# GpSimd issues the v gather of each slot before the u gather of the slot

## The chip, the cores and the metric

The kernel runs on one core of a Trainium2 chip. The metric is the device time of one execution in microseconds (us), read as the median of several runs. The profile is of one execution on that core.

## The reference, cut to what matters

The reference is one decoder layer for 1024 prompt tokens and 32 sample tokens of width 1024. Adaptive norms, one combined projection, differential attention and a gated mixing branch come first. The last part, a retrieval layer over 16384 experts, is where the change lies:

```python
q = (xb @ w_q).reshape(blk, PEER_HEADS, 2, PEER_DHALF)      # 8 heads, two halves
s1, i1 = lax.top_k(s[:, :, 0], PEER_TOPK)                   # 16 of 128 keys in each half
s2, i2 = lax.top_k(s[:, :, 1], PEER_TOPK)
top_s, sel = lax.top_k(cand, PEER_TOPK)                     # 16 of the 256 sums: 128 experts a token
g = jax.nn.softmax(top_s, axis=-1)
a = jnp.einsum('td,thkd->thk', xb, u_tab[idx])              # row u of each expert, dotted with the token
wgt = g * jax.nn.gelu(a, approximate=False)
return jnp.einsum('thk,thkd->td', wgt, v_tab[idx])          # rows v of the experts, weighted and added
```

So each token reads 128 rows of u and 128 rows of v, each of 1024 float32 values, at places that depend on the data.

## The kernel before

Three phases run one after the other: adaln_phase, projection_phase and tail_phase. The change is in tail_phase. That phase first does the attention of the sample tokens together with the first prompt tiles (the list FRONT), and from about 1490 us on the expert stage. The rest of the prompt's attention and mixing (the list BACK) runs beside the expert stage as background work, set by a timetable (AT_TICK for TensorE, ScalarE and SP, AT_SLOT for VectorE).

The expert stage works on tiles: tiles 0 to 7 are of 128 prompt tokens, tile 8 is the 32 sample tokens. A "u gather" (u_rows, L971) reads, for slot s of tile t, one expert row for each of 128 tokens into one of 8 buffers of u_rows: 128 rows of 4 KB. A "v gather" (v_rows, L981) reads for one token its 128 expert rows, one a partition, into one of 8 buffers of v_rows. Both are indirect DMAs that GpSimd issues. The loop of GpSimd for tile t (L1042 to L1048) issues the u gathers of tile t and the v gathers of tile t-1 in turn. A tile has 128 of each. In the loop of t = 8 there are 32 u gathers (the sample tokens are packed in groups of four slots) and 128 v gathers, one u gather to four v gathers; in that of t = 9 there are 32 v gathers. From tile 7's v rows on, the v ring has 12 buffers, since four of the u buffers are free.

The order of each engine is written out by hand, and semaphores join them:

- GpSimd waits in u_rows for the indices (L966; in tile 8 for the packed ones, s_pk) and for the dot that used the buffer 8 u gathers ago (L969). In v_rows it waits for the turned indices (L977) and, through s_v (L980), for TensorE to have added the group of four rows that held the buffer.
- VectorE does for slot s of tile t: dot (L1877), which needs the u gather s landed. Behind the dot of slot 1 comes weights(t-1, last) (L1888), behind the dot of slot 4 comes result(t-2) (L1895, L1897; in tile 8 behind slot 1), behind others a step of the selection of the next tile's experts and the background work. Between two tiles it copies the turned indices (L1869), and before tile 8 it packs the sample's (L1903, L1904).
- TensorE does for tick k of tile t: background work, in tick 0 the turn of the weights (L1290), and add_rows(t-1, 4k) (L1307), which takes four v rows into the sum ps_y in 16 matmuls. The first add_rows of a tile also waits until result has read ps_y (s_gy). ScalarE puts the turned weights into w_columns (L1473).

"v 8 of tile t" below is the v gather with i = 8 in GpSimd's loop for t, so it is of tile t-1's tokens. Its buffer is the one of v 0, and it waits until add_rows for v 0 to v 3 is done.

Of the kernel before, what the change touches and what calls it, by code (L numbers as in the profile page):

```python
# [517 lines left out]
def tail_phase(nc, g):  # L518
# [78 lines left out]
    for step in FRONT + [step for steps, _, _ in BACK for step in steps]:  # L597
        for key in units(*step):
            if step[0] == "satt":
                n = len(place) - main  # L600
                place[key] = (BANKS + n % SBANKS, n // SBANKS)
                last_in[n % SBANKS] = key
            else:
                place[key] = (main % BANKS, main // BANKS)
                main += 1
# [21 lines left out]
    def v_place(n):  # L627

        if n < VLAST:
            return 0, n % RV, n // RV + 1, n + 1 - RV  # L630
        lap, m = divmod(n - VLAST, VE)
        if m < RV:
            return 0, m, VLAST // RV + lap + 1, (n + 1 - VE if lap else VLAST - RV + m + 1)
        return 1, UE + m - RV, ULAST // RU + lap + 1, (n + 1 - VE if lap else ULAST - RU + UE + m - RV + 1)
# [4 lines left out]
    def token(t, i):  # L639

        return (i % GP4) * (NV[t] // GP4) + i // GP4

    with ExitStack() as ctx:
# [125 lines left out]
        with nc.Block() as block:  # L769
# [192 lines left out]
            def _(pool):  # L962
                def u_rows(t, s):
                    n = U0[t] + s
                    if s == 0:
                        pool.wait_ge(s_idx if t < PT else s_pk, t + 1 if t < PT else 2 * QS)  # L966
                    slot, _, used = u_place(n)
                    if n >= RU:
                        pool.wait_ge(s_u, used)  # L969
                    col = idx[:, t % 2, s:s + 1] if t < PT else idx_s[:, s:s + 1]  # L970
                    pool.indirect_dma_start(ur[:, slot, :], None, g.peer_u,  # L971
                                            bass.IndirectOffsetOnAxis(ap=col, axis=0)).then_inc(s_ur[slot], 16)

                def v_rows(t, i):
                    n, k = V0[t] + i, token(t, i)
                    if i == 0:
                        pool.wait_ge(s_itc, t + 1)  # L977
                    other, slot, lap, used = v_place(n)
                    if n >= RV:
                        pool.wait_ge(s_u if other and lap == ULAST // RU + 1 else s_v, used)  # L980
                    pool.indirect_dma_start((ur if other else vr)[:, slot, :], None, g.peer_v,  # L981
                                            bass.IndirectOffsetOnAxis(ap=idxT[:, t % 3, k:k + 1], axis=0)).then_inc(
                                                (s_ur if other else s_vr)[slot], 16)
# [58 lines left out]
                for t in range(TILES + 1):  # L1042
                    nu, nv = NU[t] if t <= PT else 0, NV[t - 1] if t else 0
                    for i in range(max(nu, nv)):
                        if t <= PT and i % (P // nu) == 0 and i * nu // P < nu:
                            u_rows(t, i * nu // P)
                        if i < nv:
                            v_rows(t - 1, i)  # L1048

            @block.tensor  # L1050
            def _(pe):
# [1016 lines left out]
```

## Time and profile before

| | us |
|---|---|
| median of 3 runs | 4654.85 |
| lowest and highest run | 4640.61, 4658.42 |
| the profiled execution | 4671.97 |
| its span, first to last instruction | 4670.3 |
| granted TensorE clock, mean | 0.77 of full |
| expert stage, first u gather to the end | 1492.5 to 4670.3 |

Start with the page: the share of each engine, then the slices, which show where the DMA engines are full. The chain of work that ended last says which engine's lines set the end. The list of waits then says what that engine waited for, and the timeline shows each such wait among its neighbours. In a row of the timeline the bracket gives how long the engine stood idle before the instruction and what released it; "issue" means that it waited for nothing that the profile shows.

### The profile page before, as it was taken

The numbers are of one execution on the slowest core, as the hardware profiler recorded it, in microseconds if no ns is written. First come the engines' busy times: TensorE is split into PE (matmuls) and PEld (weight loads), VectorE is DVE, ScalarE is ACT, GpSimd is POOL, SyncE is SP. The second block draws the span as 40 slices with busy tenths as digits, with TensorE's granted clock in tenths as the row PEclk, the third lists the DMA queues.
The fourth block names the chain that finished last, engine by engine and source line by source line (L and its number), as shares of the span: only waits on it lengthen the run. The fifth ranks groups of instructions, "written<-read, shape, count | busy, mean of one in ns | idle before, by whom it ended". The sixth has DMA issues, their size and how long they took to land.

```text
span 4670.3 us, 46877 instructions
## 1 busy us (share of the span) xinstructions
PE 2941.9 (63%) x16545; PEld 1779.0 (38%) x16545; DVE 2569.1 (55%) x5693; ACT 586.4 (13%) x1207; POOL 2670.9 (57%) x2513
## 2 busy tenths in 40 slices
PE   2899999896882675877365644555534344633354
PEld 1677777564772562434143322322301112300010
DVE  2466633333115896997675448467467556556411
ACT  1111133322111012333000100000000000000000
POOL 2223222233322567877676668667677777777776
PEclk7899999877986786788687776777767665565666
DMA  7322321789974999999999999999999999999999
GB/s 270 123 98 95 125 78 62 251 304 349 351 268 178 368 377 411 383 366 394 419 407 420 419 417 361 408 418 418 412 383 416 405 415 390 400 414 380 352 412 358
DMA packets 468719, 1550.14 MB, mean 332 GB/s; under 512 B 51638, under 2 KB 108407, under 8 KB 453084
## 3 DMA queue, kind: packets, MB, share of 16 engines
q0 software_dynamic: 351376, 1271.99, 69.3%
q1 hardware_dynamic: 116268, 262.92, 14.8%
q10 hardware_dynamic: 864, 12.58, 0.7%
q8 instruction: 113, 1.85, 0.2%
q14 instruction: 98, 0.80, 0.0%
HBM read 1482.18 MB, written 65.23 MB: 331 GB/s over the span
## 4 chain that ended last, share of the span: by engine, by line
POOL 32%; DMA 19%; PE 14%; issue 11%; DVE 5%; POOLq 1%; ACT 0%; SPq 0%; DVEq 0%; ACTq 0%
POOL v_rows L981 16%; POOL u_rows L971 15%; DMA v_rows<-in_peer_v,expertsT 14%; PE ps_y L1307 5%; DMA u_rows<-in_peer_u,experts 3%; PE ps_bank L1166 2%; DVE u_rows L1877 2%; DMA v_rows<-in_cache_v 2%; PE ps_bank L1160 2%; PE ps_bank L1084 1%; PE ps_y L1265 1%; PE ps_bank L1087 1%; POOL u_rows L981 1%; PE ps_y L1224 1%; DMA u_rows<-in_peer_v,expertsT 0%
## 5 line engine op out<-in xcount | busy, mean ns | idle before, releaser
L1877 DVE CUSTOM_DVE_ANT_0 u_rows<-u_rows,h_rows 128x1024 f32<-128x1024 f32 x1056 | 1292.7, 1225 | 1075.5 <-DMA u_rows<-in_peer_u,experts 903.6
L1307 PE MATMUL ps_y<-v_rows,w_columns 128*32 128x512 f32 x4016 | 806.6, 944 | 1310.2 <-DMA v_rows<-in_peer_v,expertsT 1275.4
L971 POOL DMA_INDIRECT u_rows<-in_peer_u,experts x1024 | 1114.0, 1088 | 448.4 <-issue 296.3
L981 POOL DMA_INDIRECT v_rows<-in_peer_v,expertsT x1004 | 1090.9, 1087 | 466.2 <-issue 280.2
L1307 PEld LDWEIGHTS ps_y<-v_rows,w_columns 128*32 128x32 f32 x4016 | 161.7, 147 | 1812.2 <-issue 1810.6
L374 PE MATMUL ps_z<-w_in_high,hT_high 128*128 128x512 f32 (+1 forms) x1008 | 398.9, 396 | 1.5 <-ACTq L383 1.5
L374 PE MATMUL ps_z<-w_in_high,hT_low 128*128 128x512 f32 (+1 forms) x1008 | 397.5, 394 | 0.0
L374 PE MATMUL ps_z<-w_in_low,hT_high 128*128 128x512 f32 (+1 forms) x1008 | 396.1, 393 | 0.0
L349 POOL CAST w_in_high<-w_in_buf 128x4096 fp32r<-128x4096 f32 x13 | 46.8, 3602 | 456.8 <-PE ps_z L374 427.5
L1166 PE MATMUL ps_bank<-turned_a,weights 128*128 128x256 f32 (+1 forms) x1280 | 282.6, 383 | 0.9 <-ACT turned_a L1330 0.9
L1160 PE MATMUL ps_bank<-weights,turned_a 128*128 128x256 f32 (+1 forms) x1152 | 268.9, 394 | 1.8 <-ACT turned_a L1330 1.8
L1166 PEld LDWEIGHTS ps_bank<-turned_a,weights 128*128 128x128 f32 x1280 | 243.8, 213 | 59.7 <-issue 32.9
L1160 PEld LDWEIGHTS ps_bank<-weights,turned_a 128*128 128x128 f32 (+1 forms) x1152 | 215.6, 189 | 75.9 <-issue 37.7
L423 DVE TENSOR_TENSOR z_square<-z_raw 128x512 f32<-128x512 f32 (+1 forms) x54 | 82.4, 1525 | 240.2 <-ACT z_raw L390 235.6
L374 PEld LDWEIGHTS ps_z<-w_in_low,hT_high 128*128 128x128 f32 (+1 forms) x1008 | 181.3, 180 | 53.3
L374 PEld LDWEIGHTS ps_z<-w_in_high,hT_low 128*128 128x128 f32 (+1 forms) x1008 | 180.8, 179 | 54.1
L374 PEld LDWEIGHTS ps_z<-w_in_high,hT_high 128*128 128x128 f32 (+1 forms) x1008 | 180.7, 179 | 53.6 <-ACTq L383 1.7
L1455 ACT ACTIVATE gelu_now<-a_now 128x16 f32<-128x16 f32 x66 | 14.2, 215 | 1352.1 <-DVE a_now L1877 1351.9
L1084 PE MATMUL ps_bank<-kT,qT 64*128 64x512 f32 (+3 forms) x384 | 181.0, 582 | 4.2 <-DVE att_rows L1555 2.5
L1002 POOL DMA_DIRECT2D v_rows<-in_cache_v x128 | 67.9, 531 | 191.9 <-issue 191.0
L995 POOL DMA_DIRECT2D u_rows<-in_cache_kT x128 | 68.2, 532 | 168.9 <-issue 165.9
L1362 ACT ACTIVATE prob<-ps_bank,exp_bias 128x512 f32<-128x512 f32 (+2 forms) x192 | 110.4, 578 | 301.9 <-DVE exp_bias L1523 217.9
(244 smaller groups left out, 3626.8 us busy)
## 6 DMA issues: line engine op xcount, KB each, us to landing
u_rows<-in_cache_kT POOLq DMA_DIRECT2D x128, 512.0 KB, 5.8
v_rows<-in_cache_v POOLq DMA_DIRECT2D x128, 512.0 KB, 6.1
weights<-in_peer_w_q SPq DMA_DIRECT2D x40, 1024.0 KB, 7.7
w_in_buf<-in_w_in POOLq DMA_DIRECT2D x14, 2048.0 KB, 9.4
scratch_z<-z_out SPq DMA_DIRECT2D x112, 256.0 KB, 2.0
weights<-in_w_att_out SPq DMA_DIRECT2D x20, 1024.0 KB, 18.3
weights<-in_w_gm_out SPq DMA_DIRECT2D x20, 1024.0 KB, 8.1
weights<-in_w_out SPq DMA_DIRECT2D x20, 1024.0 KB, 8.1
```

The lines of the kernel that those rows point to most:

```text
L374: last = nc.tensor.matmul(ps_z[0:r, n % RING, :], hT[lhs][:, k, t * P:t * P + r], w[rhs][:, b, k, :], start=k == 0 and (lhs, rhs) == (0, 0 ...
L423: link(nc.vector.tensor_tensor(sq[0:r, :], zs[0:r, j, :], zs[0:r, j, :], ALU.mult))
L971: pool.indirect_dma_start(ur[:, slot, :], None, g.peer_u, bass.IndirectOffsetOnAxis(ap=col, axis=0)).then_inc(s_ur[slot], 16)
L981: pool.indirect_dma_start((ur if other else vr)[:, slot, :], None, g.peer_v, bass.IndirectOffsetOnAxis(ap=idxT[:, t % 3, k:k + 1], axis=0) ...
L995: pool.dma_start(skT[:, n % KP, e], g.cache_kT[bass.ds(page, 1)].rearrange("a p h c -> (a p) h c")).then_inc(s_sk[n % KP], 16)
L1002: pool.dma_start(svr[:, n % VP, :], g.cache_vp[bass.ds(page, 1)].rearrange("a p c -> (a p) c")).then_inc(s_svp[n % VP], 16)
L1084: last = nc.tensor.matmul(dst[:, 0:wd], qT[half, par, i * P:(i + 1) * P], kT[half, par, c * CB:c * CB + wd], start=True, stop=not edge)
L1160: last = nc.tensor.matmul(dst[0:r, i * QB:(i + 1) * QB], lT[:, k, i * P:i * P + r], wr[:, slot, k, :], start=k == 0, stop=k == KD - 1)
L1166: last = nc.tensor.matmul(dst[:, jj * QB:jj * QB + n], wr[:, slot, k, jj * P:(jj + 1) * P], A[:, k, 0:n], start=k == 0, stop=k == KD - 1)
L1307: last = nc.tensor.matmul(ps_y[32 * j:32 * (j + 1), b:b + CB], wcol[:, base:base + 32], (ur if four[j][0] else vr)[:, four[j][1], b:b + CB ...
L1362: takes(nc.scalar.activation(prob[:, m, c * CB:c * CB + wd], bank(("s", p, n, m, c))[:, 0:wd], ACT.Exp, bias=nbias[:, b, m:m + 1], scale=S ...
L1877: nc.vector.tensor_tensor_reduce(ur[:, slot, :], ur[:, slot, :], hrow[:, t % 2, :], 1.0, 0.0, ALU.mult, ALU.add, a[:, s:s + 1]).then_inc(s ...
```

## The change

In GpSimd's loop the v gather of index i is issued before the u gather of the slot, not after it. Nothing else is different: the same gathers, buffers, semaphores and waits.

```diff
                 for t in range(TILES + 1):
                     nu, nv = NU[t] if t <= PT else 0, NV[t - 1] if t else 0
                     for i in range(max(nu, nv)):
+                        if i < nv:
+                            v_rows(t - 1, i)
                         if t <= PT and i % (P // nu) == 0 and i * nu // P < nu:
                             u_rows(t, i * nu // P)
-                        if i < nv:
-                            v_rows(t - 1, i)
```

## Rows read from the trace of the kernel before

**Rows 1.** The page: busy shares of the engines, and GB/s in 40 slices.
```profile
PE 2941.9 (63%) x16545; PEld 1779.0 (38%) x16545; DVE 2569.1 (55%) x5693; ACT 586.4 (13%) x1207; POOL 2670.9 (57%) x2513
...
GB/s 270 123 98 95 125 78 62 251 304 349 351 268 178 368 377 411 383 366 394 419 407 420 419 417 361 408 418 418 412 383 416 405 415 390 400 414 380 352 412 358
```

**Rows 2.** The page: chain that ended last, its shares by engine.
```profile
POOL 32%; DMA 19%; PE 14%; issue 11%; DVE 5%; POOLq 1%; ACT 0%; SPq 0%; DVEq 0%; ACTq 0%
```

**Rows 3.** The page's groups of both gathers (busy, mean ns), then one line's durations (min/median/max).
```profile
L971 POOL DMA_INDIRECT u_rows<-in_peer_u,experts x1024 | 1114.0, 1088 | 448.4 <-issue 296.3
L981 POOL DMA_INDIRECT v_rows<-in_peer_v,expertsT x1004 | 1090.9, 1087 | 466.2 <-issue 280.2
...
L981 POOL DMA_INDIRECT v_rows<-in_peer_v,expertsT x1004: 942/948/3027, 1746.7 to 4653.9; - x168
```

**Rows 4.** Waits of GpSimd: us in total, times, longest.
```profile
POOL v_rows L981 <- PE ps_y L1307: 184.1, 96, 13.2
...
POOL u_rows L971 <- DVE a_now L1877: 69.7, 57, 2.8
```

**Rows 5.** Waits of TensorE from 1745 to 4602 us, same columns.
```profile
PE ps_y L1307 <- DVE y_gated L1895: 34.8, 7, 9.0
...
PE ps_turned L1290 <- DVE w_now L1888: 25.8, 4, 15.6
```

**Rows 6.** Timeline at the start of tile 3: start us, us, engine, line.
```profile
2523.14 0.95 POOL L971 DMA_INDIRECT u_rows<-in_peer_u,experts  x1 [0.30 <-issue]
...
2533.14 1.23 DVE L1877 CUSTOM_DVE_ANT_0 u_rows<-u_rows,h_rows 128x1024 f32<-128x1024 f32 x1 [0.92 <-DMA u_rows<-in_peer_u,experts]
...
2534.30 1.22 DVE L1895 TENSOR_TENSOR y_gated<-ps_y,gate 128x1024 f32<-128x1024 f32 x1
...
2535.77 3.32 PE L1307 MATMUL ps_y<-v_rows,w_columns 128*32 128x512 f32 x16 [5.02 <-DVE y_gated L1895]
...
2539.37 0.94 POOL L981 DMA_INDIRECT v_rows<-in_peer_v,expertsT  x1 [2.93 <-PE ps_y L1307]
```

**Rows 7.** Timeline at the starts of tiles 1, 2, 4 and 7.
```profile
1765.47 3.22 PE L1307 MATMUL ps_y<-v_rows,w_columns 128*32 128x512 f32 x16 [6.89 <-DMA v_rows<-in_peer_v,expertsT]
...
2152.95 0.95 POOL L981 DMA_INDIRECT v_rows<-in_peer_v,expertsT  x1 [0.75 <-PE ps_y L1307]
...
2942.81 0.95 POOL L981 DMA_INDIRECT v_rows<-in_peer_v,expertsT  x1 [4.48 <-PE ps_y L1307]
...
4062.27 3.41 PE L1307 MATMUL ps_y<-v_rows,w_columns 128*32 128x512 f32 x16 [3.44 <-DVE y_gated L1895]
...
4066.79 0.95 POOL L981 DMA_INDIRECT v_rows<-in_peer_v,expertsT  x1 [0.30 <-issue]
```

**Rows 8.** Timeline at the turn from tile 7 to tile 8.
```profile
4388.76 1.67 POOL L981 DMA_INDIRECT v_rows<-in_peer_v,expertsT  x1 [0.30 <-issue]
...
4395.41 3.64 PE L1307 MATMUL ps_y<-v_rows,w_columns 128*32 128x512 f32 x16 [7.78 <-DMA v_rows<-in_peer_v,expertsT]
...
4400.82 0.95 POOL L971 DMA_INDIRECT u_rows<-in_peer_u,experts_sample  x1 [10.39 <-DVE gates_sample L1904]
...
4416.26 5.62 PE L1307 MATMUL ps_y<-v_rows,w_columns 128*32 128x512 f32 x32 [0.85 <-DVE y_gated L1895]
...
4422.59 0.95 POOL L981 DMA_INDIRECT v_rows<-in_peer_v,expertsT  x1 [0.30 <-issue]
```

**Rows 9.** Timeline near the end: when tile 8's weights can be used.
```profile
4620.19 1.92 PE L1307 MATMUL ps_y<-u_rows,w_columns 128*32 128x512 f32 x16 [1.64 <-DVE y_gated L1895]
```

**Rows 10.** Tiles 4 and 7 by window; last columns: granted clock, DMA share, GB/s.
```profile
2916.00:3297.00 381.00, 212.30 (x1046) 121.06 (x1042) 227.65 (x524) 20.08 (x40) 267.76 (x256) 0.75 1.02 415
4040.00:4401.00 361.00, 128.39 (x579) 31.16 (x571) 217.50 (x499) 6.55 (x19) 268.35 (x257) 0.60 0.99 383
```

**Rows 11.** From issue to landing of the v gathers, in tile 4, then tile 7.
```profile
DMA to landing us min/median/max: 5.0/10.2/17.8
...
DMA to landing us min/median/max: 5.4/6.3/12.2
```

## The prediction

> **What bounds the kernel now.** I read the page first. GpSimd is busy for 57% of the span, and from slice 15 on the DMA engines move some 350 to 420 GB/s [rows 1]. The chain that ended last is mostly GpSimd, in the two gather lines, and the landing of v rows [rows 2]. So the stage to read is the expert stage, from the first u gather to the end, about 3180 of 4670 us, and in it the question is what GpSimd waits for.
>
> One gather takes 0.948 us of GpSimd (median) and 0.30 us pass before the next can start, so the undisturbed pitch is 1.25 us [rows 3]. There are 2112 gathers (9 tiles: 8 of 128+128, one of 32+32), so 2112 x 1.25 = 2640 us of the stage is plain issuing. The means, 1.088 and 1.087 us, are 0.14 us above the median; over 2112 gathers that is some 295 us of stretched issues [rows 3]. The rest is waiting: 184 us for TensorE to free v buffers, in 96 waits, and 70 us for VectorE to free u buffers [rows 4]. I looked at the u waits by tile: all 57 for a dot lie in tile 0, where there are no v gathers. From tile 1 on only the v ring stops GpSimd, apart from one 10.39 us wait for the packed sample indices.
>
> **What the swap does to the queue.** Within tiles 1 to 7 the queue is u v u v both ways. What changes is which v stands beside which u: v i goes from position 2i+1 to 2i and u i from 2i to 2i+1. Distances within each ring stay as they are, 16 issues from a gather to the one that reuses its buffer. So the steady waits of either ring cost nothing more or less by themselves. What changes is every chain that begins at a u gather and ends at a v gather: it has two issues (2 x 1.25 = 2.5 us) less to hide in. A chain from a v gather to a u gather has 2.5 us more. The gathers pass no other queue; SP's transfers keep their semaphores.
>
> **Where a u gather holds up a v gather.** TensorE's waits in the stage say it: apart from landings, it waited 34.8 us in 7 waits for y_gated and 25.8 us in 4 for w_now, which it needs once a tile each, and hardly at all for anything else of VectorE [rows 5]. So only the tile starts couple. The chain of tile t from 2 to 7: the gather of u 4 lands, VectorE does dot 4, then result(t-2) (L1895, queued behind dot 4) empties ps_y, TensorE may start the first add_rows of the new tile, and v 8 may take the buffers of v 0. In tile 3: u 4 issued 2523.14, dot 2533.14, L1895 2534.30, TensorE 2535.77, end 2539.09, v 8 at 2539.37 after 2.93 us idle [rows 6]. Between u 4 and v 8 lie 9 issues before and 7 after, so v 8 reaches its wait 2.5 us earlier while the chain from u 4 is unchanged. The wait grows by 2.5 us.
>
> The same wait stands at v 8 of tiles 2, 4, 5 and 6: idle 0.75 us in tile 2, 4.48 in tile 4 [rows 7], the other two between them, of which 0.30 is the ordinary gap. Each of these five tiles pays the full 2.5 us: 5 x 2.5 = +12.5 us. In tile 7 TensorE ends at 4062.27 + 3.41 = 4065.68 and v 8 starts at 4066.79, so 1.11 - 0.30 = 0.8 us of cover is there: +1.7 us [rows 7]. Tile 1 has no result before it; its first add_rows stood 6.89 us for the v rows themselves, until 1765.47, behind all else it needs [rows 7]: 0.
>
> **The turn to tile 8.** There u has one gather to four v, and the v ring has 12 buffers; result(6) hangs on dot 1, v 12 on the first add_rows. From u 1 to v 12 there are 11 issues before, 9 after. TensorE's double piece starts at 4416.26; the first of its two groups ends by about 4416.26 + 3.64 = 4419.9; v 12 starts at 4422.59, a cover of 2.4 us [rows 8]. Cost about 0.1 us. A gain stands against it: the first u gather of tile 8 waits for the packed indices, and that wait ends a chain that starts at the last v gather of tile 7's loop: issued 4388.76, added 4395.41, indices turned, packed, u at 4400.82 [rows 8], 12.1 us. Now that v gather is followed directly by the u gather. After the swap, one u gather and the first v gather of the next tile lie inside these 12.1 us: two issues hidden, -2.5 us. The u chain beside it is shorter: 1.25 us for the later issue, 6.3 us for a landing [rows 11], 1.23 for a dot [rows 6], and the packing, so it doesn't take over.
>
> **The end.** The last 32 gathers are v alone both ways. The u gather before the last is one issue later against the v gathers, but what the first add_rows of tile 8's tokens waited for last was y_gated, at 4620.19 [rows 9], and that hangs on tile 7's last v rows. Cost 0.
>
> **Sum.** 12.5 + 1.7 + 0.1 - 2.5 = 11.8 us; with the mean pitch of 1.39 us (0.14 of stretch) for the two issues instead of 1.25 it is 13.5. Bounds: nothing is lost if each tile's extra wait is given back by a shorter later wait (then -2.5 to 0); +20 if the chain from u 4 also gets longer by a us a tile. I take 12, since it is nearest to the rows of five tiles. The profiled execution took 4672 us, 0.4% above the median of the three runs, 4654.85, so the sum reads 4672 to 4684 there. On the median, less a little for giving back: **4666 us**.
>
> **Rivals.** (a) *The DMA engines are the bound and the wait is given back.* In tile 4 they moved 415 GB/s with landings of 10.2 us median, in tile 7, with little background traffic, 383 GB/s and 6.3 us [rows 10, 11]. So a backlog of some 4 us, three gathers, stands in tile 4; a stop of GpSimd of 2.5 us more doesn't idle the engines, and the shorter landings after it would shorten the waits at v 12 to v 28. Against it: GpSimd can't issue faster than 1.25 us a gather afterwards, and tile 7, with its free engines, has the same pitch. The busy share of the DMA engines decides nothing, being 1.02 and 0.99. If it holds in tiles 2 to 6 only 1.7 + 0.1 - 2.5 remains: 4654 us. The Trainium skill (DMA: Bandwidth & Descriptors, "Where 436 GB/s comes from") puts the ceiling of the ports at 435 GB/s. By that rule tile 4 runs at 95% of it, which speaks for this rival, and the sum would be near zero; tile 7's rate doesn't bear it out. (b) *Slower.* The late first group pushes the background work behind it: TensorE owes products of 7 us between groups, VectorE's select steps sit behind L1895, and v 12 and v 16 wait too. It decides if the group after the first ends later than 10 us (8 issues) after it. Each of six tiles would pay about 2.5 us twice more: 11.8 + 30 = +42, or half of that if only three tiles do; 4680 to 4697 us. Against it: v 12 moves with v 8, so TensorE has its old distance. (c) *Faster.* The stretched issues, 295 us, depend on what VectorE does at the time; if the swap puts a tenth of them off that, it is -30 us, 4637 us with the cost above. For it: the stretch is the largest loss that isn't plain issuing. Against it: the queue is still alternating and the dots still follow the landing of u by the same time, so phase to phase nothing moves. (d) *The swap does nothing:* it is a shift by one issue, and all tile starts hide it: 4655 us. Against it stand the waits at v 8.
>
> **How the numbers follow.** Forecast 0.50 (own range 4658 to 4676), (a) and (d) together 0.27, (b) 0.15, (c) 0.08. I count a difference beyond 0.5% (23 us, about what a measurement of this kernel can tell from no change) as faster or slower. The forecast, (a) and (d) are all within it. Slower: (b) mostly and a little of the forecast's upper end, 0.16. Faster: 0.07. Within: 0.77. The range leaves out most of (c) and the upper part of (b): 4644 to 4688.
>
> **What would show it.** In the changed kernel's trace: v 8's idle time about 3.2, 5.4 and 7.0 us in tiles 2, 3 and 4 and 5 to 6 in tiles 5 and 6, still released by TensorE, with y_gated ahead of it; in tile 7 about 2 us; TensorE's total for y_gated up from 34.8 by about 15 us, since the last v rows of the old tile come earlier and u 4 later. GpSimd's total wait for TensorE up from 184 by some 14 us. The wait before tile 8's first u gather about 7.9 instead of 10.39. A total for TensorE up by much less, or landings in tiles 2 to 6 shorter, would speak for (a); waits also at v 12 and v 16 for (b); a mean issue under 1.08 us for (c). The forecast is wrong if dot 4 is not what result(t-2) waits for, or if the random late landings of single v gathers (up to 13 us a wait [rows 4]) fall otherwise by more than the effect.

## The result, and the profile after

| | before | v first |
|---|---|---|
| median | 4651.74 us (22 runs) | 4662.15 us (22 runs) |
| lowest, highest | 4631.83, 4666.45 | 4646.87, 4676.61 |
| the profiled execution | 4670.3 us span | 4651.2 us span |
| first u gather | 1492.49 us | 1472.42 us |
| ratio | 1 | 1.0025, 95% interval 1.0015 to 1.0036 |

The change costs 10 us, a quarter of a percent. It is inside the 0.5% that I called "within", and it is not nothing: the interval leaves out 1. A second measurement, below, gave 19 us, with an interval that overlaps this one.

The two profiled executions say the opposite, 4651.2 against 4670.3 us, and this is the first thing to read rightly. Here are lines from the page of v first: the rate in 40 slices and the two gather groups. (Its chain that ended last has the shares of [rows 2] within one point.)

```profile
GB/s 276 121 96 102 118 78 62 251 324 370 343 254 203 384 386 411 365 356 389 419 410 401 419 419 364 401 420 417 398 391 419 399 417 389 406 414 395 358 420 365
...
L971 POOL DMA_INDIRECT u_rows<-in_peer_u,experts x1024 | 1104.2, 1078 | 452.6 <-issue 295.6
L981 POOL DMA_INDIRECT v_rows<-in_peer_v,expertsT x1004 | 1087.7, 1083 | 481.4 <-issue 274.8
```

The first gather went out 20 us earlier than in the profile of before, and no edit lies ahead of it. From the first gather to the end there are 3178.8 us after and 3177.8 before. So this pair shows no gain; all of its 19 us lie ahead of the stage. And inside the stage the mean issue is 1078 and 1083 ns against 1088 and 1087 [rows 3]. The stretch over the 0.948 us, summed over all 2112 gathers, is 271 us here and 287 before, and 308 in a second profile of the same v first kernel (its means are 1098 and 1100). It differs by 37 us between two executions of one program. A single profile can't show an effect of 10 us in the span; it can show where a wait stands.

The waits do show it. GpSimd's in v first, then TensorE's in the stage (total us, times, longest):

```profile
POOL v_rows L981 <- PE ps_y L1307: 204.1, 101, 12.5
...
POOL u_rows L971 <- DVE a_now L1877: 74.2, 59, 4.0
```

```profile
PE ps_y L1307 <- DVE y_gated L1895: 46.6, 7, 10.4
PE ps_turned L1290 <- DVE w_now L1888: 33.8, 4, 15.8
```

GpSimd's wait for freed v buffers is 20 us longer than in [rows 4], TensorE's for y_gated 12 us longer than in [rows 5]. The place is the one forecast. Start of tile 3 in v first, to be laid beside [rows 6] (u 4 was issued at 2506.90):

```profile
2521.24 1.23 DVE L1877 CUSTOM_DVE_ANT_0 u_rows<-u_rows,h_rows 128x1024 f32<-128x1024 f32 x1 [3.49 <-DMA u_rows<-in_peer_u,experts]
...
2522.39 1.22 DVE L1895 TENSOR_TENSOR y_gated<-ps_y,gate 128x1024 f32<-128x1024 f32 x1
...
2523.86 3.64 PE L1307 MATMUL ps_y<-v_rows,w_columns 128*32 128x512 f32 x16 [10.38 <-DVE y_gated L1895]
...
2527.80 1.18 POOL L981 DMA_INDIRECT v_rows<-in_peer_v,expertsT  x1 [11.69 <-PE ps_y L1307]
```

Now v 8 of tiles 2, 4, 5, 6 and 7, to be laid beside [rows 7]; then the turn to tile 8, beside [rows 8]:

```profile
2138.70 0.94 POOL L981 DMA_INDIRECT v_rows<-in_peer_v,expertsT  x1 [4.48 <-PE ps_y L1307]
...
2932.84 0.94 POOL L981 DMA_INDIRECT v_rows<-in_peer_v,expertsT  x1 [6.91 <-PE ps_y L1307]
...
3317.54 1.99 POOL L981 DMA_INDIRECT v_rows<-in_peer_v,expertsT  x1 [5.73 <-PE ps_y L1307]
...
3686.50 0.95 POOL L981 DMA_INDIRECT v_rows<-in_peer_v,expertsT  x1 [4.48 <-PE ps_y L1307]
...
4059.16 0.94 POOL L981 DMA_INDIRECT v_rows<-in_peer_v,expertsT  x1 [4.39 <-PE ps_y L1307]
...
4387.17 0.94 POOL L971 DMA_INDIRECT u_rows<-in_peer_u,experts_sample  x1 [7.23 <-DVE gates_sample L1904]
...
4406.75 1.65 POOL L981 DMA_INDIRECT v_rows<-in_peer_v,expertsT  x1 [0.85 <-PE ps_y L1307]
```

Read the brackets: every v 8 now stands for TensorE, even that of tile 7, which went straight through before. The wait ahead of tile 8's first u gather fell from 10.39 to 7.23 us. In v first a u gather stands too, in the middle of tile 4, which none did before (that gather, u 45, had 0.30 us there; v 44 had stood for 7.93 us, against 2.85 now):

```profile
3048.91 1.69 POOL L971 DMA_INDIRECT u_rows<-in_peer_u,experts  x1 [3.98 <-DVE a_now L1877]
```

For the experiments I use one number of each kernel: the idle time ahead of v 8 less the gap of 0.30 us, summed over tiles 1 to 7, with v 12 in the place of v 8 in tile 8. Call it **W8**. It is 12.7 us before and 36.4 us with v first. The idle time ahead of all other v gathers, counted in the same way, went from 152.6 to 144.8 us; I call it the other v waits.

### The profile page after: what moved, and what is told of

It is laid out like the page before. It is cut to its first block, busy times and chain, and to the rows that moved or that the text cites. A ratio compares the mean times of both kernels' runs of the same rounds, so it can differ in the third digit from the quotient of the medians.

```text
span 4651.2 us, 46877 instructions
## 1 busy us (share of the span) xinstructions
PE 2923.7 (63%) x16545; PEld 1764.3 (38%) x16545; DVE 2571.1 (55%) x5693; ACT 584.4 (13%) x1207; POOL 2653.9 (57%) x2513
## 4 chain that ended last, share of the span: by engine, by line
POOL 31%; DMA 20%; PE 14%; issue 11%; DVE 6%; POOLq 1%; ACT 0%; SPq 0%; DVEq 0%; ACTq 0%
POOL v_rows L981 15%; DMA v_rows<-in_peer_v,expertsT 15%; POOL u_rows L971 14%; PE ps_y L1307 5%; DMA u_rows<-in_peer_u,experts 2%; DVE u_rows L1877 2%; PE ps_bank L1160 2%; DMA v_rows<-in_cache_v 2%; PE ps_bank L1084 1%; PE ps_bank L1166 1%; POOL u_rows L981 1%; PE ps_y L1265 1%; PE ps_bank L1087 1%; PE ps_y L1224 0%; DMA u_rows<-in_peer_v,expertsT 0%
## 5 line engine op out<-in xcount | busy, mean ns | idle before, releaser
L971 POOL DMA_INDIRECT u_rows<-in_peer_u,experts x1024 | 1104.2, 1078 | 452.6 <-issue 295.6
L981 POOL DMA_INDIRECT v_rows<-in_peer_v,expertsT x1004 | 1087.7, 1083 | 481.4 <-issue 274.8
L995 POOL DMA_DIRECT2D u_rows<-in_cache_kT x128 | 67.8, 530 | 155.7 <-issue 152.6
```

Source lines behind the costliest of these rows:

```text
L971: pool.indirect_dma_start(ur[:, slot, :], None, g.peer_u, bass.IndirectOffsetOnAxis(ap=col, axis=0)).then_inc(s_ur[slot], 16)
L995: pool.dma_start(skT[:, n % KP, e], g.cache_kT[bass.ds(page, 1)].rearrange("a p h c -> (a p) h c")).then_inc(s_sk[n % KP], 16)
```

## The experiments

Theory: the swap costs because a chain that starts at u 4 and ends at v 8 has two issues less to hide in. Rivals: the DMA engines are the bound, and waits are given back; or the cost lies in the rest of the shifted queue. Each ratio is against the kernel before, measured anew with each batch of experiments (its medians were 4646.61 to 4649.31 us), with its 95% interval; it can differ by 0.1% from the quotient of the two medians. Idle times in brackets and at the turn to tile 8 include the gap of 0.30 us; those "less the gap" and the sums do not.

**v first, result behind dot 3.** The queue is that of v first, and the chain starts one u gather earlier.

```diff
-                        if s == (4 if t < PT else 1) and t >= 2:
+                        if s == (3 if t < PT else 1) and t >= 2:
                             result(t - 2)
```

> Edit: the changed kernel, and result(t-2) moved from behind dot 4 to behind dot 3 in tiles 2 to 7. Theory (the cost is the chain from a u gather over result to v 8): the chain now starts at u 3, so it has again 9 issues to v 8, as in the kernel before. The idle time before v 8, summed over tiles 2 to 7, falls from the changed kernel's 36 us to about 13, and the time to that of the kernel before or up to 2.5 us less, for the two issues hidden at the turn to tile 8: ratio 0.999 to 1.000. Rival (the cost comes from elsewhere in the shifted queue, its stretched issues or its landings): ratio stays at 1.0025.

Ratio 0.9992 (0.9981 to 1.0003). W8 is 21.9 us, of which 9.4 lie in tile 3. The cost is gone with the queue still swapped, so the theory holds where it could have fallen. W8 did not come down to 13. Of the 9 us that are left over the kernel before, 6.7 lie in tile 3, to which I return, and 4.0 in tile 2 (4.4 us there, 0.45 before), while tiles 5 and 6 are below the kernel before.

**v first, result behind dot 2.** The same edit with 2 in the place of 3.

> Edit: the changed kernel with result(t-2) behind dot 2: from u 2 to v 8 there are 11 issues, 13.8 us. Theory: v 8's waits are at about 8 to 13 us (tile 3 most of them), the wait ahead of tile 8's first u gather is 7 to 8 us, ratio 0.998 to 0.9995: with result early the swap costs little. Rival (the swap's cost doesn't go through result): 1.0015 or more.

Ratio 0.9997 (0.9976 to 1.0018), a little above the range expected, though its interval covers it; W8 9.4 us, as expected; the wait ahead of tile 8's first u gather 8.4 us. TensorE's wait for y_gated has fallen from 46.6 to 10.8 us:

```profile
PE ps_y L1307 <- DVE y_gated L1895: 10.8, 4, 3.4
```

Tile 2 did not move: v 8 stands 4.5 us there, as with result behind dot 3. Its add_rows no longer waits for y_gated but for w_columns, the turned weights, which ScalarE wrote only behind two background exponentials, and these waited for VectorE:

```profile
2142.23 3.64 PE L1307 MATMUL ps_y<-v_rows,w_columns 128*32 128x512 f32 x16 [8.92 <-ACT w_columns L1473]
```

So in tile 2 another chain ends at v 8, and with result earlier it is the one that ends last.

**u first, result behind dot 2.** The same edit in the kernel before.

> Edit: the kernel before (u first), and result(t-2) behind dot 2 instead of dot 4. Theory: from u 2 to v 8 there are 13 issues, 16.3 us, against a chain of 12.7 to 16.6 us, so the waits at v 8 (12.6 us in all in the kernel before) nearly vanish: about 11 us less, ratio 0.9975. Rival (GpSimd's waits are given back, the DMA engines being the bound): ratio 1.000, with other v waits longer by as much. A second rival: TensorE's last add_rows of the old tile is not ready for dot 2, VectorE waits, and the gain is halved.

Ratio 0.9991 (0.9979 to 1.0003). With result behind dot 2 the two orders measure 0.9997 and 0.9991, so the swap's cost can no longer be told from nothing. W8 fell by 9.2 us to 3.5, of which 3.0 are tile 2, where add_rows again waits for w_columns (v 8 stood 0.45 us there before), but the time fell by a third of the 11 us expected, if at all. The row of v 16 in tile 4 says where part of it went: it stands 6.25 us, and stood 1.6 us in the kernel before.

```profile
2956.67 1.73 POOL L981 DMA_INDIRECT v_rows<-in_peer_v,expertsT  x1 [6.25 <-PE ps_y L1307]
```

At this place giving back is real, and it repeats: in the four kernels in which v 8 of tile 4 does not stand, v 16 stands 5.1 to 7.5 us less the gap, and in the nine in which v 8 stands 3 us or more, it stands at most 1.4. How much comes back in all is less sure. The other v waits went up from 152.6 to 156.7 us, but two profiles of v first differ by 9 us in that sum. The second rival, that VectorE waits at the earlier result, I did not look into.

**v leads by three places.**

```diff
                     for i in range(max(nu, nv)):
-                        if t <= PT and i % (P // nu) == 0 and i * nu // P < nu:
-                            u_rows(t, i * nu // P)
-                        if i < nv:
-                            v_rows(t - 1, i)
+                        for n in range(0 if i == 0 else i + 2, i + 3):
+                            if n < nv:
+                                v_rows(t - 1, n)
+                        if t <= PT and i % (P // nu) == 0 and i * nu // P < nu:
+                            u_rows(t, i * nu // P)
```

> Edit: the v gathers lead the u gathers by three places instead of one (v 0 v 1 v 2 u 0 v 3 u 1 ...). Theory: the chain from u 4 to v 8 has 3 issues where the kernel before has 9, so each of tiles 2 to 6 pays 3 x 2.5 = 7.5 us, tile 7 6.7 us, tile 8 some 5 us, less 3 at the turn: about 45 us, ratio 1.009 to 1.010; all of it idle time before v 8. Rival (given back): ratio under 1.003. Rival (the swap's cost is one of who goes first, not of distance): ratio 1.0025.

Ratio 1.0168 (1.0153 to 1.0184), 78 us instead of 45. W8 is 68.7 us, 56 more than before, which is the theory's share and more. The rest is new: in tile 1 the other v waits are 35.3 us against 6.0, and the tile, from its first gather to that of the next, takes 415.2 us against 383.6. There is no y_gated in tile 1; TensorE waited there for the exponentials. Its largest such wait from 1700 to 2160 us (total, times, longest; line 1097 is L1096 of the kernel before, moved by the edit), which is 0.2 us, once, in the kernel before:

```profile
PE ps_bank L1097 <- ACT prob L1363: 29.4, 13, 3.7
```

So, by the rows, a second chain of the same kind exists: VectorE reaches the background step of its slot only after the dot, ScalarE's exponentials follow it, then TensorE's attention step, and add_rows stands behind that. In all, TensorE waited 45 us for exponentials in tile 1, and 2.4 in the kernel before.

**v leads by three, result behind dot 1.** It tells the two chains apart: both edits above, with `if s == 1 and t >= 2`.

> Edit: v gathers lead by three places, and result(t-2) behind dot 1 instead of dot 4. Theory: the chain from u 1 over result to v 8 has 9 issues again, so the waits at v 8 fall from the 69 us of the lead by three to about 15 to 25 (the weights' turn now follows dot 1 too late for less). What stays of the 1.0168 is what does not go through result: the waits inside tile 1, 35 us there against 6, where TensorE's scores and ScalarE's exponentials wait for VectorE. Expected ratio 1.007 to 1.009. Rival (all of it hangs on result): 1.001. Rival (nothing hangs on result): 1.015 or more.

Ratio 1.0105 (1.0085 to 1.0126), W8 28.8 us, tile 1's other v waits 31.7 us. Moving result took 0.6% off, 29 us. The ratio and W8 are above what I expected; tile 1 kept its 32 us, as it should if it doesn't hang on result. A third of W8, 9.5 us, is v 8 of tile 2, again with add_rows waiting for w_columns. W8 and tile 1 are 16 and 26 us over the kernel before, of 49 us by the ratio (42 between the medians). But outside tile 1 the other v waits are 15 us shorter than before, and what makes up for these I have not traced.

**v first only from i = 16 on**, and **v first only for i under 16, not in tile 8.**

```diff
                     for i in range(max(nu, nv)):
+                        first = i >= 16                 # the other kernel: i < 16 and t < PT
+                        if first and i < nv:
+                            v_rows(t - 1, i)
                         if t <= PT and i % (P // nu) == 0 and i * nu // P < nu:
                             u_rows(t, i * nu // P)
-                        if i < nv:
+                        if not first and i < nv:
                             v_rows(t - 1, i)
```

> Edit: v first only for i of 16 and more, so the first 16 slots of each tile keep the order of the kernel before and some 7/8 of the queue has the new one. Theory: the steady part costs nothing, u 4 to v 8 has its 9 issues: ratio 1.000 within 0.001. Rival (the shift of the whole queue costs: background work of TensorE that hangs on VectorE's slots, or stretched issues): ratio 1.002 or more.

> Edit: v first only for i under 16, in tiles 1 to 7; the rest of the queue and tile 8 keep the order of the kernel before. Theory (the cost is the 7 issues from u 4 to v 8 instead of 9): the waits at v 8 are as long as in the full swap, 30 to 36 us over tiles 2 to 7, although 15/16 of the positions are unchanged, and the gain at the turn to tile 8 is absent (its wait 10 us, not 7): ratio 1.003. Rival (the cost lies in the steady part): v 8 as in the kernel before, ratio 1.000. Open: whether tile 3's extra, 11 us at v 8 in each kernel with v first so far even where only i of 16 and more was swapped, comes with the order at the start or with the order before it. If before it, v 8 of tile 3 is near 5 us here.

From 16 on: ratio 1.0016 (1.0000 to 1.0032), above the 1.000 within 0.001 that I expected; the interval holds the rival's 1.002 as well, so the time does not decide. W8 is 23.6 us, 10.6 of them in tile 3. Without tile 3 it is 13.0 us, against 10.1 before. In this kernel v 15 and v 16 stand side by side, so the ring of v is one issue shorter there; v 16 stood 14.5 us over tiles 1 to 7, less the gaps, and 6.2 before. Up to 15: ratio 1.0051 (1.0032 to 1.0069), W8 24.8 us, in tile 3 6.3. So the order at the start of the tiles is enough for the cost. Tile 3's extra is the exception: it comes mostly with the order ahead of the tile's start (10.6 us against 6.3), though from 16 on there are 9 issues from u 4 to v 8. That the start alone costs more than the full swap isn't shown, since the interval overlaps that of v first measured again (1.0042). Two things would make it cost more, one of them forgotten when I wrote what I expected: this kernel has no gain at the turn to tile 8 (that wait is 10.4 us, as before), and where it turns from u first to v first, the last v gather of a tile and the first of the next stand side by side, so the ring of v itself is one issue shorter. v 0 pays for that; in tile 3 it stands 7.92 us, against 4.5 before:

```profile
2497.38 1.17 POOL L981 DMA_INDIRECT v_rows<-in_peer_v,expertsT  x1 [7.92 <-PE ps_y L1310]
```

The full swap doesn't have this: it keeps the distances within each ring. W8 here, 24.8, is under the 30 to 36 I expected. In tile 3 part of the stop is taken at v 0; in tiles 2 and 5, where v 8 stands 2.5 us less than with v first, v 0 stands less than 1 us more, and the reason stays open.

**Tile 3.** In the kernels with v first by one place ahead of the tile's start, and the weight load where it was, u 4 of tile 3 takes 14.3 to 16.4 us from issue to dot, 10.0 before. Before and with v first, the DMA engines moved 422 and 418 GB/s between the two, as much as in the fastest of the 40 slices (420 in both pages). With v first in that time (packets, bytes), then the gathers' queue, with v first and before:

```profile
DMA packets 1525, 5.98 MB, mean 418 GB/s; under 512 B 174, under 2 KB 229, under 8 KB 1375
...
q0 software_dynamic: 1288, 4.69, 80.3%
...
q0 software_dynamic: 867, 3.16, 77.4%
```

The rate is the same, the amount of data moved until its dot differs: 5.98 against 4.22 MB. Of the 1.76 MB more, 1.53 are the gathers' own. I tried one suspect, a weight load of SP, which is issued 6.5 us behind u 4 with v first and 7.5 us behind it before:

```diff
+                    if (m, j) == (2, 12):
+                        sp.wait_ge(s_u, U0[3] + 5)
                     sp.dma_start(wr[:, slot], src[c]).then_inc(s_w8[slot], 16)
```

> Edit: the changed kernel, and SP holds the 1 MB load of the third mixing step's first query weights back until dot 4 of tile 3 is done. Question: why u 4 of tile 3 took 14.3 us from issue to dot with v first, 10.0 before. Theory (that load comes into the backlog ahead of u 4: 1 MB at 420 GB/s is 2.5 us): u 4 of tile 3 takes 11 to 12 us and the wait at v 8 of tile 3 falls from 11.4 to 8 or 9. Rival (the backlog is that of the gathers, which GpSimd issues without a stop at v 0): both stay within 1 us. The ratio, 1.002 to 1.0025, can't tell them apart; the two numbers of the trace can.

u 4 took 12.5 us and v 8 stood 10.3 us in place of 11.4; ratio 1.0020 (1.0003 to 1.0036). The landing falls short of the 11 to 12 us expected, and the wait fell by 1.1 us where I expected 2.4 to 3.4. The second profile of v first has 15.3 and 12.0 us, so two profiles of one kernel differ by 1.0 and 0.6 us in these numbers, and the effect is not far above that spread. The load explains about half of the longer landing at most. What goes with the landing better is the stop at v 0 just before, in which fewer gathers are added to the queue. Idle less the gap at v 0, and u 4 from issue to dot, in tile 3: 7.6 and 9.6 us (v first up to 15), 4.2 and 10.0 (before), 3.4 and 12.5 (late load), 2.2 and 14.3 (v first), 2.2 and 15.5 (result behind dot 3), 1.0 and 16.4 (from 16 on). The second profile of v first, below, falls out of that order with 3.4 and 15.3. So do the two kernels with v ahead by three, which stop 0.0 us at v 0 and have landings of 10.3 and 11.6 us; but they stop 6.3 and 5.6 us at v 4. A count fits all but one: where 17 to 20 gathers were issued in the 30 us up to u 4, it took 9.6 to 11.6 us, and where 21 to 23 were, 14.3 to 16.4 (the late load: 21 and 12.5). That is an argument from rows, no experiment, so what sets the number of gathers ahead, and what of the landing it makes, stays open.

**v first once more.**

> The changed kernel itself, once more, for a second profile beside the others. Theory: ratio 1.0025 as before, within 0.001; v 8 waits 33 to 37 us over tiles 2 to 7, tile 3 again 10 to 11 us of them; the 14.6 us of other v waits in tile 1, which the other kernels with v first by one place don't show (5.4 to 7.9), should fall back to that if they were chance.

Ratio 1.0042 (1.0020 to 1.0063), 19 us, above the 1.0025 within 0.001 that I expected, though the interval overlaps the first. W8 33.5 us, tile 3 12.0 of them, other waits in tile 1 7.2: the 14.6 of the first profile were chance. The wait for v buffers as a whole is up by 10 us here, by 20 in the first profile:

```profile
POOL v_rows L981 <- PE ps_y L1307: 193.7, 94, 12.3
```

**u leads by three places** in tiles 0 to 7.

```diff
-                        if t <= PT and i % (P // nu) == 0 and i * nu // P < nu:
-                            u_rows(t, i * nu // P)
+                        for n in range(0 if i == 0 else i + 2, i + 3) if t < PT else (i,):
+                            if t <= PT and n % (P // nu) == 0 and n * nu // P < nu:
+                                u_rows(t, n * nu // P)
```

> Edit: the u gathers lead by three places in tiles 0 to 7 (u 0 u 1 u 2 v 0 u 3 v 1 ...); result stays behind dot 4. Theory: 13 issues from u 4 to v 8, as with u first and result behind dot 2, so v 8's waits are 0 to 4 us in all, tile 1's other v waits not above 6 us, and the ratio 0.998 to 1.000: the curve over the lead (u by 3, u by 1, v by 1, v by 3) is flat on the u side, since a wait can't fall below nothing, and rises on the v side. Rival (symmetric, each place is worth the same): 0.995 or less. Rival (v rows that come later cost TensorE): above 1.000, with other v waits longer.

Ratio 1.0010 (0.9990 to 1.0030), W8 0.4 us. That is above the range expected, though not clear of it. The curve is flat on this side: u by 3, 1.0010; u by 1, 1; v by 1, 1.0025; v by 3, 1.0168. A wait that is gone can't pay more, and v 16 took it over in tile 4, with 7.83 us. Yet the other v waits are 6.9 us shorter than before in all, and the time did not fall; which term offsets this I have not traced.

```profile
2962.51 1.74 POOL L981 DMA_INDIRECT v_rows<-in_peer_v,expertsT  x1 [7.83 <-PE ps_y L1308]
```

**u first, v first in tile 8 alone, result behind dot 2.** The order has `first = t == PT`, and result the 2.

> Edit: u first in tiles 0 to 7, v first in tile 8 alone, and result(t-2) behind dot 2. The two gains together: v 8 waits as with u first and result behind dot 2 (3.5 us in all), and the wait ahead of tile 8's first u gather 2.5 us shorter, about 8 to 8.5 us instead of 10 to 11. Theory: ratio 0.9985 to 0.999 (the ratio of result behind dot 2 alone was 0.9991, with other v waits longer by 4 us), which is faster than both kernels. Rival (GpSimd's shorter waits are given back): 1.000.

Ratio 0.9980 (0.9962 to 0.9997), 4641.86 us against 4649.31. W8 is 4.4 us, and the turn's wait:

```profile
4392.23 0.94 POOL L971 DMA_INDIRECT u_rows<-in_peer_u,experts_sample  x1 [7.94 <-DVE gates_sample L1907]
```

It beats both kernels, by a hair clear of no change against the one before. The swap's one gain shows in the wait (10.39 us before, 11.43 with result behind dot 2 alone) and can be had without its cost. In the time it isn't shown by itself: the interval overlaps that of result behind dot 2 alone, 0.9991.

| kernel | ratio | W8, us | other v waits, us |
|---|---|---|---|
| before | 1 | 12.7 | 152.6 |
| v first | 1.0025 | 36.4 | 144.8 |
| v first once more | 1.0042 | 33.5 | 135.8 |
| v first, late load | 1.0020 | 32.5 | 138.8 |
| v first, result behind dot 3 | 0.9992 | 21.9 | 140.6 |
| v first, result behind dot 2 | 0.9997 | 9.4 | 150.4 |
| v first from 16 on | 1.0016 | 23.6 | 153.6 |
| v first up to 15 | 1.0051 | 24.8 | 157.1 |
| v leads by 3 | 1.0168 | 68.7 | 170.4 |
| v leads by 3, result behind dot 1 | 1.0105 | 28.8 | 163.2 |
| u first, result behind dot 2 | 0.9991 | 3.5 | 156.7 |
| u leads by 3 | 1.0010 | 0.4 | 145.7 |
| v first in tile 8 only, result behind dot 2 | 0.9980 | 4.4 | 153.2 |

## Why the prediction was right, and where it wasn't

The forecast was 4666 us and +12 us; the medians are 4662.15 and +10.4, and +19.2 in the second measurement. The mechanism was right; that the number came out so close is in part luck, since terms that were too small met others that were too small with the opposite sign.

**The chain and its place: right, and shown.** The same swapped queue with result one dot earlier is at 0.9992, with result two dots earlier at 0.9997, against 1.0025 and 1.0042. v 8 grew in each of tiles 2 to 7, in both profiles. In tile 1 v 8 does not stand, and the end of the stage has no new wait, as said.

**Tile 1: put at nothing, and it isn't.** From its first gather to that of tile 2 it takes 383.6 us before, 392.0 and 392.7 with v first, and 391.1 to 392.2 in the three other kernels that have v first by one place in every slot, those with result moved too. TensorE's waits for ScalarE's exponentials in it are 2.4 us before and 9.8 to 13.8 in these five profiles. That the waits make the 8 us isn't shown: with v first from 16 on they are 12.9 us and the tile takes 386.8, and with u ahead by three they are 1.0 and it takes 392.3. Nor does it show in the ratio of the kernels with result moved, which is back at 1.

**The size of the wait: too small.** The forecast for W8 was about +14 us; it is +24 and +21. Of tiles 5 and 6 the numbers came close (5.7 and 4.5 us of idle time, forecast 5 to 6), and of tile 4 (6.9, forecast 7.0). In the second profile these are 4.5, 4.5 and 5.7. Tile 3 gave 11.7 for 5.4, since I took the landing of u 4 as unchanged, and it went from 10.0 to 14.3 us. Tiles 2 and 7 gave 1 to 2.5 us more than forecast in the first profile: I counted the two lost issues at 1.25 us each, but the nine issues from u 4 to v 8 had been lengthened by 1.0 and 2.2 us in all, and the seven of the new phase were not. In the second profile tile 2 is at the forecast, 3.3 us, and in tile 7, 4.5 us, the chain itself was longer, 14.6 us from u 4 to v 8 against 13.4. So 2.5 us a tile is a mean: apart from tile 3, the two profiles have 1.3 to 4.2.

**Giving back: half a rival that I set against the forecast.** With v first, the other v waits are 8 and 17 us shorter than before, while W8 is 24 and 21 us longer; with u first and result early it is the reverse. So (a) is not a case against the theory but a factor in it. If the one profile of before is typical, a third and four fifths of the change at v 8 come back in other waits; with 9 us between two profiles of one kernel in that sum, the share is no more than a guess. Both the wait and the discount, which I sized at one us, were too small, and this is why the 12 us came out right. The profile's busy share of the DMA engines, 1.00 to 1.02 in tiles 1 to 6 as in [rows 10], could not tell this. The Trainium skill (DMA: Bandwidth & Descriptors, "Where 436 GB/s comes from") puts the ports' ceiling at 435 GB/s; this case's engines moved 418 to 422 GB/s where they held up u 4, so by that rule there was little more to be had at the start of tile 3; no kernel here moved more than 424 GB/s between u 4 and its dot. Rival (a), that waits come back, was nearer to the runs than my one us. It did not make the sum zero, as v leads by 3 shows.

**The turn to tile 8: right.** 10.39 became 7.23 and 7.7 us, forecast 7.9. v 12 cost 0.5 us for 0.1.

**In-tile coupling: wrong as stated, and its cost at this size is open.** I wrote that only the tile starts couple, from a list of waits in which nothing else of VectorE stood. A list of waits shows the chains that are late now, not those with little slack. With the lead at three tile 1 is 31 us longer, with and without result moved, and a second chain, through ScalarE's exponentials, is what the rows show there. With v first GpSimd's other v waits there hardly show it (7.2 and 14.6 us, before 6.0), but TensorE's waits for exponentials do (above). Rival (b), that groups after the first would each wait as well, did not come true at one place of lead. The wait for w_columns in tile 2 is a third chain that I left out. And one wait was not foreseen at all: u 45 of tile 4, 3.3 to 6.2 us less the gap in every kernel with v first at that place, while the wait at v 44 shrank by 5 us or more.

**(c), stretched issues:** they move by 37 us between two profiles of one kernel, without pattern by order. The mean of 1.078 us in the first profile is the sign that I named for (c), and the second profile has 1.098: such a mean from one profile tells nothing at this size.

## What to carry to other kernels

When two streams share an in-order queue, swapping them costs nothing within either; look for the chains that start in one stream and end in the other, and count the issues between the two ends before and after. A first estimate of the price is the number of issues lost times the pitch, less the slack, per crossing: here 2.5 us, against 1.3 to 4.2 measured, and 9 in the tile where the landing at the chain's start became longer as well. In a stage whose transfers are backed up a wait that was removed can come back in part at the next. Move the work that closes the chain (here result) before moving the queue, and look for the next chain just behind it (here w_columns).

## What the runs showed of the hardware

The GpSimd issue of a gather of 128 rows of 4 KB is 0.948 us (median), and 1.08 to 1.10 us on the mean; between two profiles of v first the mean over all 2112 issues went from 1.076 to 1.094 us, which is 37 us in all. From its issue to its dot, u 4 took 6.2 us in tile 7, over which the engines moved 391 GB/s on the mean (v first), and 9.6 to 16.4 us in tile 3, with 417 to 424 GB/s under way in between, over all kernels.
